# State-space stage: where the decay's subtraction and minimum are computed

**Trace summary.** How to read it: one execution, slowest core, us unless ns; L and a number is a source line. 1 busy time by engine, 2 the same in 40 slices (tenths; PEclk the granted TensorE clock), 3 DMA queues, 4 the chain that set the end, 5 groups by cost and what they waited for, 6 DMA issues and landing times.

```text
span 1752.2 us, 30797 instructions
## 1 busy us (share of the span) xinstructions
PE 1714.4 (98%) x12360; PEld 1600.3 (91%) x12360; DVE 1359.9 (78%) x2072; ACT 999.9 (57%) x1558; POOL 680.6 (39%) x417
## 2 busy tenths in 40 slices
PE   9989999988999999999999999999999999999997
PEld 8989999987999989999778999999999877899997
DVE  6858877566687869985797699787996599669795
ACT  6475545684654554576564566456477556366462
POOL 7631104961310166344474511038344366431113
PEclk9999999999999999999999999999999999999999
DMA  8435555541455554464345455555455235545552
GB/s 293 146 113 180 193 175 176 193 128 54 145 188 185 179 180 160 158 211 142 104 145 189 148 181 189 179 185 176 150 181 182 97 130 182 181 144 193 184 178 85
DMA packets 80926, 288.23 MB, mean 164 GB/s; under 512 B 9104, under 2 KB 9360, under 8 KB 80656
## 3 DMA queue, kind: packets, MB, share of 16 engines
q1 hardware_dynamic: 79776, 283.15, 49.0%
q10 hardware_dynamic: 1008, 3.11, 0.5%
HBM read 285.18 MB, written 1.05 MB: 163 GB/s over the span
## 4 chain that ended last, share of the span: by engine, by line
PE 92%; DVE 4%; ACT 2%; issue 1%; DMA 0%; POOL 0%; SPq 0%; DVEq 0%; ACTq 0%; POOLq 0%
PE lin L718 24%; PE lin L720 23%; PE lin L719 23%; PE lin L745 4%; PE logit L745 4%; PE logit L746 2%; PE lin L746 2%; PE stat L834 1%; PE stat L1237 1%; PE tr L1237 1%; ACT w_hi L1302 1%; PE logit L1200 1%; PE logit L1109 1%; PE logit L1131 1%; PE logit L1033 1%
## 5 line engine op out<-in xcount | busy, mean ns | idle before, releaser
L1302 ACT ACTIVATE w_hi<-w_raw 128x1024 fp32r<-128x1024 f32 (+1 forms) x546 | 537.8, 1033 | 352.0 <-PE lin L720 249.6
L514 POOL TENSOR_TENSOR w_lo<-w_raw,w_hi 128x1024 fp32r<-128x1024 f32 (+1 forms) x197 | 473.5, 2415 | 337.6 <-ACT w_hi L1302 234.2
L514 DVE TENSOR_TENSOR w_lo<-w_raw,w_hi 128x1024 fp32r<-128x1024 f32 (+1 forms) x349 | 482.5, 1387 | 33.2 <-ACT w_hi L1302 31.0
L718 PE MATMUL lin<-h_pair,w_hi 128*128 128x256 f32 x1424 | 407.4, 286 | 3.3 <-DVE h_pair L523 2.4
L718 PE MATMUL lin<-hid_pair,w_hi 128*128 128x256 f32 x1408 | 402.1, 286 | 2.2 <-DVE hid_pair L523 1.7
L719 PE MATMUL lin<-h_pair,w_hi 128*128 128x256 f32 x1424 | 402.8, 283 | 0.0
L720 PE MATMUL lin<-h_pair,w_lo 128*128 128x256 f32 x1424 | 402.8, 283 | 0.0
L719 PE MATMUL lin<-hid_pair,w_hi 128*128 128x256 f32 x1408 | 398.3, 283 | 0.0
L720 PE MATMUL lin<-hid_pair,w_lo 128*128 128x256 f32 x1408 | 398.3, 283 | 0.0
L718 PEld LDWEIGHTS lin<-h_pair,w_hi 128*128 128x128 f32 x1424 | 273.0, 192 | 6.0 <-issue 3.9
L719 PEld LDWEIGHTS lin<-h_pair,w_hi 128*128 128x128 f32 x1424 | 273.1, 192 | 1.1 <-issue 0.7
(11 more groups left out here) (368 smaller groups left out, 3038.1 us busy)
## 6 DMA issues: line engine op xcount, KB each, us to landing
w_raw<-in_upA SPq DMA_DIRECT2D x112, 512.0 KB, 3.9
w_raw<-in_upB SPq DMA_DIRECT2D x64, 512.0 KB, 4.2
w_raw<-in_xbc SPq DMA_DIRECT2D x48, 512.0 KB, 4.4
w_raw<-in_dnA SPq DMA_DIRECT2D x32, 512.0 KB, 3.6
w_raw<-in_dnB SPq DMA_DIRECT2D x32, 512.0 KB, 3.7
w_raw<-in_z SPq DMA_DIRECT2D x32, 512.0 KB, 4.4
w_raw<-in_gates SPq DMA_DIRECT2D x32, 512.0 KB, 4.1
w_raw<-in_ps SPq DMA_DIRECT2D x32, 512.0 KB, 3.9
```

Of the source, the lines that this page charges most:

```text
L514: eng.tensor_tensor(w_lo[slab.slot][:, half, part], w_raw[slab.slot][:, half, part], w_hi[slab.slot][:, half, part].bitcast(F32), ALU.subt ...
L718: nc.tensor.matmul(out, lhs[0], rhs[0], start=first, stop=False)
L1302: nc.scalar.activation(w_hi[slab.slot][:, half, part], w_raw[slab.slot][:, half, part], ACT.Copy)\
```

**Timings so far.**

| | before |
|---|---|
| median of 3 runs | 1752.15 us (1751.64 to 1754.2) |
| profiled execution, span | 1752.2 us |
| TensorE busy | 1714.4 us (98%) |
| VectorE busy | 1359.9 us (78%) |
| ScalarE busy | 999.9 us (57%) |
| GpSimd busy | 680.6 us (39%) |
| chain that ended last | TensorE 92%, VectorE 4%, ScalarE 2% |

**Reference program.**

```python
A_cs = jnp.cumsum(A, axis=-1)
seg = A_cs[..., :, None] - A_cs[..., None, :]
Lmat = jnp.exp(jnp.where(tril, seg, -jnp.inf))
CB = jnp.einsum('bclgn,bcsgn->bcgls', Cc, Bc)
y_diag = jnp.einsum('bcgls,bgecls,bcsgep->bclgep', CB, Lmat, X)
```

**Patch.** ScalarE makes a negated copy of the running sums by token. VectorE no longer subtracts. It takes the minimum of the running sums and the source's own sum for the two diagonal blocks only, a pair of heads at a time: one result goes to `decay`, the other back to its place in `logit`. ScalarE subtracts through the exponential's bias, in two activations for each head, the larger of which reads `logit` in PSUM. TensorE's running sums for pair c+2 now wait for the exponentials of pair c.

```diff
@@ tiles
+        neg_cum_sb = sb("neg_cum_sb", [P, 2 * SH])
+        neg_cum = neg_cum_sb[:, :].rearrange("p (t h) -> p t h", t=2)
@@ TensorE
                 def running_sums(c):
                     if c >= 2:
-                        pe.wait_ge(s.ssd_seg, SH * l + 2 * c - 2)
+                        pe.wait_ge(s.ssd_exp, SH * l + 2 * c - 2)
@@ ScalarE
                     if n == 3:
                         act.wait_ge(s.dt_tr, l + 1)
+                        nc.scalar.activation(neg_cum_sb[:, :], tr[:, 2 * SH:4 * SH], ACT.Copy, scale=-1.0)
...
+                act.wait_ge(s.dt_tok, l + 1)
+
+                def ssd_decay(c):
+
+                    act.wait_ge(s.ssd_seg, XCH * l + c + 1)
+                    for head in (2 * c, 2 * c + 1):
+                        nc.scalar.activation(decay[:, head % 4, 0:T], logit[:, head % 4, :], ACT.Exp, bias=neg_cum[:, 0, head:head + 1])
+                        nc.scalar.activation(decay[:, head % 4, T:T + P], decay[:, head % 4, T:T + P], ACT.Exp,
+                                             bias=neg_cum[:, 1, head:head + 1]).then_inc(s.ssd_exp, 1)
+
                 for m in range(XCH // 2):
-                    for head in range(4 * m, 4 * m + 4):
-                        act.wait_ge(s.ssd_seg, SH * l + head + 1)
-                        nc.scalar.activation(decay[:, head % 4, :], decay[:, head % 4, :], ACT.Exp).then_inc(s.ssd_exp, 1)
+                    ssd_decay(2 * m)
+                    ssd_decay(2 * m + 1)
                     done(slab_at("gates", m, l))
@@ VectorE
-                    for head in (2 * c, 2 * c + 1):
-                        for t, (lo, n) in enumerate(((0, T), (T, P))):
-                            ins = ts(decay[:, head % 4, lo:lo + n], logit[:, head % 4, T - n:T],
-                                     dt_tok[:, 1, t, head:head + 1], 0.0, ALU.subtract, ALU.min)
-                        ins.then_inc(s.ssd_seg, 1)
+                    at = 2 * (c % 2)
+                    for t, out in ((1, decay[:, at:at + 2, T:T + P]), (0, logit[:, at:at + 2, 0:P])):
+                        cum_here = dt_tok[:, 1, t, 2 * c:2 * c + 2].unsqueeze(2).to_broadcast([P, 2, P])
+                        ins = tt(out, logit[:, at:at + 2, t * P:t * P + P], cum_here, ALU.min)
+                    ins.then_inc(s.ssd_seg, 1)
```

**After the run.** Change in run time: +1.1%.

| | before | after |
|---|---|---|
| median of 4 runs each | 1753.18 us (1751.64 to 1754.33) | 1774.48 us (1770.72 to 1777.04) |
| profiled execution, span | 1752.2 us | 1775.1 us |
| ratio after/before | | 1.0112, 95% interval 1.0095 to 1.0129 |

The change makes the kernel slower by 1.1%. The forecast was 1767 us, between 1761 and 1772. The direction came as forecast, and the time lies 2.5 us above the range.

What follows compares the result with a forecast made beforehand. TensorE was taken to set the time where the change acts. Stalls of 8.1 us a layer, 16.2 us for two layers, less 1.0 us saved, made 15 us more: 1767 us, between 1761 and 1772.

Steps and rivals of the forecast that it cites:

- The direction: Whole kernel: slower, by 15 us; chance 0.92 of slower by over 0.2%.
- TensorE's one wait for VectorE's product near the start of the stage: Ahead of the second output of the first state-space stage: a 1.1 us wait, of which 0.5 us a layer is saved.
- five places a layer: Running sums after pairs 4, 6, 8, 10, 12: stalls of 0.6, 1.75, 2.0, 1.75 and 2.0 us, 8.1 a layer.
- none at odd pairs: Running sums that wait for odd pairs: no cost, because the output's own wait comes later.
- ScalarE's place in its queue: Exponentials of even pairs: their start is set by ScalarE's order, behind weight rounding and a tanh or squaring, not by VectorE.
- the sum of the stalls: Running sums of both layers: 8.1 us a layer, 16.2 less 1.0, so 15 us more; nothing is caught up.
- The length of a pair's exponentials: ScalarE, two activations a head: a pair takes an estimated 1.25 us instead of 0.98.
- Pair 2 and the saved start-up wait: Start of each stage: no stall at pair 2, and 0.5 us a layer saved of TensorE's wait for VectorE.
- The rival named for the other side: Even pairs' exponentials run in time, only the start-up wait goes: 1750.5 us; chance of within 0.2% was 0.05.

Runs made afterwards that it cites:

- the second comparison: The follow-up runs on one chip: the changed kernel once more and three variants, sharing 19 runs of the kernel before, median 1753.57 us.

**Why the prediction missed the range though its mechanism held.**

The kernel became slower because TensorE, which is almost never out of work in this stage (busy 62.88 of 64.00 us before), now waits for ScalarE's exponentials before it may overwrite a half of the PSUM tile, and they stand in ScalarE's order behind a weight rounding that can begin only when TensorE's own wide product has ended. TensorE waits there 12 times, 17.4 us in all, where the kernel before has no such wait. In what follows, the stall at an even pair of heads is the one that its exponentials cause: TensorE's running sums of the pair two further on must go where theirs stood.

- **The direction and the place.** The prediction said that TensorE bounds the stage, that less work for VectorE gives back only TensorE's one wait for VectorE's product near the start of the stage, and that five places a layer stall, with none at odd pairs. TensorE is the bound: with VectorE's work reduced and the exponentials moved ahead of the rounding, the kernel took 1753.88 us against 1753.57 of the kernel before, so halving VectorE's part alone buys nothing that can be measured. Odd pairs did not stall. Of the even ones six did, and not five.
- **The new wait is the price, not the added ScalarE work by itself.** With the off-diagonal block passed through SBUF again and TensorE released by VectorE, but all biased exponentials kept, the kernel took 1753.67 us, ratio 0.9999. With nothing but the wait moved from VectorE to the exponentials in the kernel before, it took 1767.09 us. The longer exponentials cost only through that wait: they make most of the difference between 1767.09 and the 1772.58 us of the whole change on the same chip.
- **The order is what makes the wait long.** The prediction's argument was that ScalarE's place in its queue, and not VectorE, sets the start. The trace has VectorE's result for pair 6 ready at 869.06 us and the exponential begun at 873.51. Moving the exponentials ahead of the rounding brought back 18.7 of 19.0 us. The Trainium skill says under "TensorE: Matmul & The Clock Gate", section "Architectural detail: the array is 16× 32×32, not 1× 128×128", that ScalarE's queue is strictly first in, first out. The trace agrees, with its 4.45 us between ready and begun.
- **The step that failed is the sum of the stalls.** The prediction had none at pair 2 and 0.6, 1.75, 2.0, 1.75 and 2.0 us after it, 8.1 us a layer, less 0.5 us saved of the wait at the start: 7.6. Measured by starts, pair 2 stalls 0.65 us and the others 0.76, 1.92, 2.20, 1.92 and 2.20. The start-up wait did shrink, by 0.64 us, but pair 2 took that back at once, so a stage grew by the five later stalls, 9.0 us. Two terms were wrong.
  - The length of a pair's exponentials. The prediction had 1.25 us instead of 0.98, that is 0.27 us more. Release included, a pair takes 0.97 us with one activation a head (the kernel before with the wait alone moved) and 1.46 us with two (873.51 to 874.97), that is 0.49 us more. The 0.98 was half of a row of four in 1.97 us whose fourth activation began only at 869.59, just after VectorE's input for it (869.55). Without that hold-up two last 0.92 us, so that 0.98 came near 0.97 is luck.
  - Pair 2 and the saved start-up wait, which were counted as if apart. Pair 2 is behind a rounding too: in the changed kernel its exponentials ran from 854.28 to 855.67 us, and TensorE's sums started at 855.73, as long after the sums of pair 2 itself (3.56 us) as in the kernel before (3.55). Nothing was gained at the start of a stage.
- **The other part of the miss is no effect of the change.** With the stages' measured growth of 18.1 us in place of 15.2, the prediction's sum would have been 1752.15 + 18.1 = 1770.3 us, inside its range. The same kernels on another occasion gave 1772.58 against 1753.57 us, and the changed kernel's runs at a mean clock of 0.993 and more took 1770.7 to 1772.6 us, at the range's edge. The median of 1774.48 us mixes such runs with two at 0.990 and 0.991, one of which has its profile: a second dip of TensorE's granted clock, from about 412 to 424 us, before the first state-space stage, cost it some 4 us. The prediction rested on a single execution, and its range left no room for runs with a second dip.
- **The rival named for the other side** (exponentials in time all the same, 1750.5 us) fell. VectorE hands over earlier, but the exponentials of pair 6 began 8.40 us after TensorE's sums of that pair (865.11 to 873.51), against 8.37 before (859.77 to 868.14). Its time is also not the sum of its terms: 1752.15 us less 0.5 us a layer is 1751.15, and less the whole 1.1 us a layer it is 1749.95.

**What to carry to other kernels.**

When a change lets another engine read a buffer in place, the writer's reuse of it inherits everything that stands ahead of that reader in its queue. Here that was a rounding that waited for TensorE itself. Look up the reader's queue position in the trace, not its busy share (57% here), and move it ahead of whatever waits for the producer. Such a stall repeats in every round, so get the one round right to a tenth of a microsecond, the first rounds among them, before multiplying. And do not book a saving that stands just ahead of a new wait: here 0.64 us saved was lost in the next 0.65.

**What the runs showed of the hardware.**

- One activation of 128x384 became two of 128x256 and 128x128. The starts of a head's work were 0.65 us apart (873.51 and 874.16) against 0.41 us for the single one (two in 0.92 us, each 0.51 long): 0.24 us for the second instruction. The Trainium skill, "ScalarE: Activation LUTs", section "Rules for kernel authors", gives about 0.3 us plus 0.83 ns for each element. By it the two would last an estimated 0.51 and 0.41 us. The trace has 0.470 and 0.399 us, and they overlap, so that the split costs a little less than that page's fixed part.
- The same exponential lasted 470 ns reading PSUM and 496 ns reading SBUF (medians of 64).
- VectorE's minimum of 128x256 elements took 0.41 to 0.42 us, whether it wrote to SBUF or back into the PSUM it had read, at a start-to-start of 0.33 us.
- TensorE's granted clock has a dip shortly before 400 us in every profiled execution. It comes after a stretch from 388 to 392 us in which TensorE is busy 1.10 of 4.00 us, and the windows behind it show 0.50 to 0.64, which is mostly the 1.2 GHz level of the two. In one execution a second dip followed from about 412 to 424 us (0.65, 0.50, 0.57), behind 4 us in which TensorE had been busy 3.63 us. Against the kernel before, that execution was 0.4 us late ahead of this dip and 4.6 us late behind it. In the other five TensorE was busy 3.25 to 3.56 us in the same 4 us, and the clock stayed at 1.00 there. Of the 47 runs of the second comparison 8 had a mean clock of 0.991 or 0.992, whatever the kernel, and were 3 to 6 us above the median of their kernel. Whether each of those had this second dip was not profiled, nor is it settled what starts it.
